# Hybrid decoder step on one core: modulation tables spread between the projections, old states scaled later, output projection with its SSD half first

**Profiler page.** How to read it: one execution, slowest core, us unless ns; L and a number is a source line. 1 busy time by engine, 2 the same in 40 slices (tenths; PEclk the granted TensorE clock), 3 DMA queues, 4 the chain that set the end, 5 groups by cost and what they waited for, 6 DMA issues and landing times.

```text
span 1229.4 us, 15464 instructions
## 1 busy us (share of the span) xinstructions
PE 1156.9 (94%) x6445; PEld 542.5 (44%) x6446; DVE 302.9 (25%) x667; ACT 153.0 (12%) x257; POOL 37.1 (3%) x47
## 2 busy tenths in 40 slices
PE   5998998959999999999999999999999999999996
PEld 3665646644535344342435343535253535344332
DVE  2345412361202021221212121212020202121143
ACT  1442230131000010100001000000000001010102
POOL 1033000200000000000000000000000000000000
PEclk9889996979899999999999999999999999999998
DMA  9582267079999999999999999999999999999991
GB/s 383 206 307 107 71 246 312 1 292 413 415 374 418 429 427 427 425 430 426 425 427 429 427 428 429 428 428 428 429 429 428 427 430 429 428 426 430 427 419 68
DMA packets 36627, 452.66 MB, mean 368 GB/s; under 512 B 3936, under 2 KB 6368, under 8 KB 6880
## 3 DMA queue, kind: packets, MB, share of 16 engines
q1 hardware_dynamic: 36256, 449.31, 86.9%
q0 software_dynamic: 320, 2.60, 0.5%
HBM read 447.99 MB, written 3.91 MB: 368 GB/s over the span
## 4 chain that ended last, share of the span: by engine, by line
PE 73%; DMA 21%; DVE 3%; ACT 2%; issue 1%; SPq 0%; DVEq 0%
PE ps L591 71%; DMA arena<-in_w_exp 19%; DMA arena<-in_w_front 2%; DVE arena L1332 2%; ACT arena L1251 1%; DMA arena<-in_xT 0%; PE ps L954 0%; PE ps L741 0%; SPq L507 0%; DVE arena L1738 0%; DVE arena L1338 0%; DVE arena L1736 0%; DVE arena L1717 0%; PE ps L876 0%; PE ps L759 0%
## 5 line engine op out<-in xcount | busy, mean ns | idle before, releaser
L591 PE MATMUL ps<-arena 128*64 128x512 f32 (+10 forms) x6200 | 1126.3, 526 | 61.9 <-DVE arena L1332 25.7
L591 PEld LDWEIGHTS ps<-arena 128*64 128x64 f32 (+5 forms) x6200 | 513.8, 150 | 663.2 <-issue 579.2
L1251 ACT ACTIVATE arena<-ps 128x1024 f32<-128x1024 f32 x46 | 45.5, 1022 | 533.5 <-PE ps L591 533.5
L1332 DVE TENSOR_TENSOR arena<-arena 128x1024 f32<-128x1024 f32 (+12 forms) x91 | 75.4, 846 | 58.2 <-ACT arena L1259 16.8
L1674 DVE TENSOR_SCALAR arena<-ps 128x1024 f32<-128x1024 f32 x15 | 18.3, 1223 | 267.0 <-PE ps L591 267.0
L1332 DVE TENSOR_TENSOR arena<-arena,ps 128x320 f32<-128x320 f32 (+2 forms) x116 | 57.0, 494 | 69.3 <-PE ps L591 64.3
L1682 DVE TENSOR_SCALAR arena<-ps 128x1024 f32<-128x1024 f32 x15 | 18.4, 1224 | 187.9 <-PE ps L591 187.9
L1259 ACT ACTIVATE arena<-arena 128x1024 f32<-128x1024 f32 x16 | 16.9, 1057 | 244.3 <-DVE arena L1674 229.1
L1667 DVE COPY arena<-arena 128x64 f32 (+3 forms) x32 | 5.0, 192 | 124.9 <-PE ps L591 124.9
L1332 DVE TENSOR_TENSOR arena<-ps,arena 128x64 f32<-128x64 f32 (+10 forms) x39 | 13.3, 355 | 62.2 <-PE ps L591 43.9
L1660 DVE TENSOR_SCALAR arena<-arena 128x64 f32<-128x64 f32 (+3 forms) x96 | 22.9, 302 | 0.0
(11 more groups left out here) (145 smaller groups left out, 176.2 us busy)
## 6 DMA issues: line engine op xcount, KB each, us to landing
arena<-in_w_exp SPq DMA_DIRECT2D x192, 2048.0 KB, 22.7
arena<-in_w_front SPq DMA_DIRECT2D x38, 1024.0 KB, 11.0
arena<-in_s0T SPq DMA_DIRECT2D x1, 2048.0 KB, 14.2
out_ssmsT<-arena POOLq DMA_DIRECT2D x1, 2048.0 KB, 7.7
arena<-in_xT SPq DMA_DIRECT2D x1, 1280.0 KB, 5.9
out_yT<-arena SPq DMA_DIRECT2D x4, 320.0 KB, 3.1
arena<-in_vec SPq DMA_DIRECT2D x1, 898.0 KB, 19.1
arena<-in_con SPq DMA_DIRECT2D x1, 551.0 KB, 14.8
```

Source lines behind the costliest of these rows:

```text
L591: return pe.matmul(o, l, r, start=start, stop=stop, skip_group_check=True)
L1251: A(moe[name].rearrange("p (a b) -> p a b", a=2), ps[:, bank:bank + 2, :], ACT.Copy).then_inc(done, 1)
L1332: return V.tensor_tensor(o, a, b, op)
```

**Starting point.**

- median of 3 runs: 1230.14 us (1229.13 to 1230.41)
- the profiled execution: its own time, its span: 1231.89 us, 1229.4 us
- TensorE busy: 1156.9 us (94%)
- VectorE, ScalarE, GpSimd busy: 302.9, 153.0, 37.1 us
- DMA over the span: 452.66 MB, 368 GB/s
- chain that ended last: TensorE 73%, DMA 21% (expert weights 19%, front weights 2%), VectorE 3%, ScalarE 2%
- 210 to 250 us: clock, DMA share: 1.00, 0.00
- 270 to 320 us: clock, DMA share, rate: 0.93, 1.00, 419 GB/s
- 185 to 203 us: clock, DMA share: 0.50, 1.01 to 1.04

**Reference program.**

```python
def layer(x, c, ssm0, conv0, lp):                       # 256 prompt tokens, 8 sequences of 8 sample tokens
    ada = (silu(c) @ lp['w_ada'] + lp['b_ada'])[:, None, :]
    sh_m, sc_m, gt_m, sh_f, sc_f, gt_f = split(ada, 6)  # six modulation tables, each (9, 1024)
    h = rmsnorm(x, lp['g_mix']) * (1.0 + sc_m) + sh_m
    mix, ssm_new, conv_new, v_rows = parallel_mixers(h, ssm0, conv0, lp)
    x = x + gt_m * mix
    h = rmsnorm(x, lp['g_ffn']) * (1.0 + sc_f) + sh_f
    x = x + gt_f * moe(h, lp)                           # 32 experts, three 1024 x 1024 float32 weights each

def parallel_mixers(h, ssm0, conv0, lp):
    u_a, v_a, z, xbc, dt_raw = split(h @ lp['w_in'])
    s_a = spatial_mix(rmsnorm(gelu(v_a)), ...)          # a block over each chunk of 128 tokens
    out_a = rmsnorm(gelu(u_a) * s_a)                    # first half of 512
    y, ssm_new = ssd(conv(xbc), softplus(dt_raw), ..., ssm0)
    out_b = rmsnorm(y * silu(z))                        # second half of 512, the SSD half
    return concatenate([out_a, out_b]) @ lp['w_out'], ssm_new, ...
```

**Modification.** The tables 3 to 5 (`SH_F`, `SC_F`, `GT_F`) take other places among the projections, in the order of the loads and on every engine: before they stood after z, after u and after u, now after v, after z and after u. The block weights of the spatial mix (`rep_mm`, `rep_read`) are made a little later on TensorE and VectorE. GpSimd waits for the normalised v rows before it scales the old states, no longer after. The units of the output projection are stored with the SSD half first, and TensorE waits for them one at a time in the first column, not for all four ahead of it. Some tables go through another PSUM bank.

```diff
-FRONT: "xbc" 4, "ada2" 4, "v" 2, "z" 2, "ada3" 4, "u" 2, "ada4" 4, "ada5" 4, "out" 4
+FRONT: "xbc" 4, "ada2" 4, "v" 2, "ada3" 4, "z" 2, "ada4" 4, "u" 2, "ada5" 4, "out" 4
-CATB_B = (0, 4, 6)
+CATB_B = (0, 1, 6)
@@ tensor
+            pe.wait_ge(xbc_line, 5)
+            ada_sums(GT_M, 7)
             pe.wait_ge(xbc_line, KC)
             ... rep_mm matmuls
-            ada_sums(GT_M, 7)
...
-            pe.wait_ge(gelu_done, 1)
+            pe.wait_ge(gelu_done, 3)
+            ada_sums(SH_F, 5)
             project("z", 0, ZB[0])
+            ada_turn(3, SH_F, 5)
...
-            pe.wait_ge(gelu_done, 2)
             project("z", 1, ZB[1])
-            pe.wait_ge(gelu_done, 3)
+            pe.wait_ge(ada_ready, 4)
             project("z", 2, ZB[2])
...
             pe.wait_ge(z_silu, 1)
-            ada_sums(SH_F, 2)
+            ada_sums(SC_F, 2)
             pe.wait_ge(y_read, NT)
             spatial(2)
-            ada_turn(3, SH_F, 2)
+            ada_turn(4, SC_F, 2)
...
             project("u", 0, UB[0])
-            pe.wait_ge(ada_ready, 4)
+            pe.wait_ge(ada_ready, 5)
             project("u", 1, UB[1])
             project("u", 2, UB[2])
             pe.wait_ge(z_silu, 2)
-            ada_sums(SC_F, 4)
-            pe.wait_ge(s_read, 1)
-            ada_sums(GT_F, 1)
+            ada_sums(GT_F, 4)
             pe.wait_ge(st1_ready, 1)
             pe.wait_ge(cat_ready, 1)
             turn_cat(0, CATB_B[0], 4, catb_tr)
-            ada_turn(4, SC_F, 4)
             pe.wait_ge(s_read, NT)
             turn_cat(2, CATB_B[2], 4, catb_tr)
-            ada_turn(5, GT_F, 1)
-            pe.wait_ge(ada_ready, 5)
             turn_cat(1, CATB_B[1], 4, catb_tr)
+            ada_turn(5, GT_F, 4)
...
-            for j in range(4):
-                landed(FIRST["out"] + j)
             for m in range(KC):
                 pe.wait_ge(catTb_ready, NT)
+                if m == 1:
+                    pe.wait_ge(ada_ready, 6)
...
                 for i in range(KC):
-                    k = i if m == KC - 1 else (i + 4) % KC
+                    k = (i + 4) % KC
+                    u = FIRST["out"] + i // 2
+                    if m == 0 and i % 2 == 0:
+                        landed(u)
                     if m == 0 and k == 0:
                         pe.wait_ge(catTa_ready, NT)
...
-            pe.wait_ge(ada_ready, 6)
@@ scalar, vector: copy_ada and ada_rows of tables 3 to 5, and the block weights, at the matching places
@@ gpsimd
             pool.wait_ge(decays, 1)
+            pool.wait_ge(v_ready, 1)
             ... s0T *= decay, four operations of 128 x 1024
-            pool.wait_ge(v_ready, 1)
@@ host: the units of w_out
-        return unit(a["w_out"][0], two, slice(0, D))
+        at = (2 * j + 4) % KC
+        return unit(a["w_out"][0], slice(at, at + 2), slice(0, D))
```

More of the change, by code:

```diff
@@ L163, in constants @@
     return out
-FRONT = [(name, j) for name, units in (("ada0", 4), ("ada1", 4), ("xbc", 4), ("ada2", 4), ("v", 2), ("z", 2), ("ada3", 4),
-                                       ("u", 2), ("ada4", 4), ("ada5", 4), ("out", 4)) for j in range(units)]
+FRONT = [(name, j) for name, units in (("ada0", 4), ("ada1", 4), ("xbc", 4), ("ada2", 4), ("v", 2), ("ada3", 4), ("z", 2),
+                                       ("ada4", 4), ("u", 2), ("ada5", 4), ("out", 4)) for j in range(units)]
 FIRST = {}
@@ L852, in _ @@
                 for i in range(KC):
-                    k = i if m == KC - 1 else (i + 4) % KC
+                    k = (i + 4) % KC
+                    u = FIRST["out"] + i // 2
+                    if m == 0 and i % 2 == 0:
+                        landed(u)
                     if m == 0 and k == 0:
                         pe.wait_ge(catTa_ready, NT)
-                    last = mm(ps[:, OUTB[m % 2], 0:T], unit(FIRST["out"] + k // 2)[:, k % 2, m * P:(m + 1) * P], catT[:, k, :],
-                              i == 0, i == KC - 1)
-                    if m == KC - 1 and k % 2 == 1 and k < KC - 1:
+                    last = mm(ps[:, OUTB[m % 2], 0:T], unit(u)[:, k % 2, m * P:(m + 1) * P], catT[:, k, :], i == 0, i == KC - 1)
+                    if m == KC - 1 and i % 2 == 1 and i < KC - 1:
                         last.then_inc(front_used, 1)
@@ L1205, in _ @@
             A(st0, ps[:, 7, :], ACT.Copy).then_inc(st0_ready, 1)
+            copy_ada(3, 5)
             root(2, ssv)
@@ L1208, in _ @@
                 through(ACT.Silu, zs, ZB, "z", t, z_silu, 3 + t)
-            copy_ada(3, 2)
+            copy_ada(4, 2)
             for t, (t0, n) in enumerate(TILES):
@@ L1221, in _ @@
                 through(ACT.Gelu, ug, UB, "u", t, gelu_done, 5 + t)
-            copy_ada(4, 4)
             for t, (t0, n) in enumerate(TILES):
@@ L1228, in _ @@
             ins.then_inc(cat_sq, 1)
-            copy_ada(5, 1)
             root(4, ss9[:, 0])
+            copy_ada(5, 4)
             for b in range(NSEQ):
@@ L1402, in _ @@
             dve.wait_ge(ld_vec, 16)
[L1403 to L1410, removed]
             dve.wait_ge(dt_exp, 1)
@@ L1526, in _ @@
             decay_sel(0)
+            dve.wait_ge(rep_mm, 1)
+            step(tt(w_sp, w_sp, wide(cn("upto"), 1, AH), ALU.mult))
+            for h in range(AH):
+                tt(wblk[0:TS, h, :].rearrange("p (b j) -> p b j", b=NSEQ), wide(ps[0:TS, 2, h * SL:(h + 1) * SL], 1, NSEQ),
+                   cn("upto_s", TS).rearrange("p (b j) -> p b j", b=NSEQ), ALU.mult)
+            for t in range(2):
+                V.tensor_copy(bsp[:, t, :], vc("b_sp"))
+            V.tensor_copy(bsp[0:TS, 2, :], ps[0:TS, 2, 64:64 + AH]).then_inc(rep_read, 1)
             ada_rows(GT_M, 7)
@@ L1546, in _ @@
             step(tt(heads(st1), heads(st0), wide(dec[:, 6 * H:7 * H], 2, HD), ALU.mult))
+            ada_rows(SH_F, 5)
             y_sum(2)
@@ L1554, in _ @@
                 add_bias(t)
-            ada_rows(SH_F, 2)
+            ada_rows(SC_F, 2)
             dve.wait_ge(cat_sq, 1)
@@ L1566, in _ @@
             turned(0, CATB_B[0], 4, catb_tr, 1, catTb_ready)
-            ada_rows(SC_F, 4)
             dve.wait_ge(cat_sq, 2)
@@ L1576, in _ @@
                 turned(t, CATB_A[t], 0, cata_tr, 1 + i, catTa_ready)
-            ada_rows(GT_F, 1)
+            ada_rows(GT_F, 4)
             gains(2, SC_F, "g_ffn")
```

**Predicted.** Expert weights flow at 413 to 430 GB/s, so only their start counts, set by the output projection. Savings 3.5 + 6 + 3 = 12.5 us, less about 0.5, give 1218.1 us, range 1212.5 to 1225.5 us in 8 of 10 cases.

**After the run.** Change in run time: -1.5%.

| | before | after |
|---|---|---|
| median | 1230.28 us (1229.13 to 1230.96, 4 runs) | 1210.94 us (1208.16 to 1212.56, 4 runs) |
| ratio | | 0.9851, 95% interval 0.9825 to 0.9877 |
| span of the profiled execution | 1229.4 us | 1206.3 us |
| TensorE starts on the output projection | 203.1 us | 180.0 us |
| wait of the fifth expert load | 72.8 us | 61.9 us |

The change takes 19.3 us off the median.

What follows compares the result with a forecast made beforehand.

Steps and rivals of the forecast that it cites:

- An earlier output projection moves the end by as much: Output projection, starting at 203.1 to 203.3 us: shifting its start moves the end equally, since loads and experts behind keep their order.
- The stall ahead of 119.7 us: TensorE waited 4.1 us for two VectorE products while GpSimd scales old states; scaling later was to save 3.5 us.
- One modulation table's sums instead of two behind the projection u: Behind u, the second table ended at 191.4 us through an 11.0 us load; one table there saves some 6 us.
- The turns between these sums and the projection: 191.4 to 203.1 us, clock 0.50: full clock saves up to 5 us, 3 counted, as the gated half's chain then limits.
- Output units that land late: At the output projection: units landing late were to take about 0.5 us off the gain.
- The way to the other side: z and u land late, each some 4 us plus 1.2 GHz; GpSimd slows VectorE behind v: 1234 us; slower over 0.2%: 0.05.

**Why the prediction named the right parts and came out too small.**

The main cause of the measured outcome is that the output projection starts earlier, and two parts of the change bring that about. GpSimd's later scaling of the old states is worth 7.9 us alone in the kernel before, and putting it back in the changed kernel costs 8.1 us. The order of the tables and output units is worth 10.3 us, and 10.1 us in the changed kernel with the scaling put back; by a second median of the changed kernel, 1209.40 us, it would be 11.8 us. Forecast was a gain of 12.0 us (3.5 for the scaling, 9 for the order, 0.5 taken off for late output units); measured are 19.3 us (1230.28 to 1210.94 us), and the time lies 1.6 us below the forecast range. Of the missing 7.3 us, about 4.4 are the scaling's and 1.8 the order's; the rest is no more than the 1.2 us between the medians of the kernel before in two sets of runs (1230.28 and 1229.08 us).

**An earlier output projection moves the end by as much: right to within 3.5 us.** The expert stream waits for the store of the sample states behind that projection. Over all eight traces the distance between the start of the projection and the end of the span varies by 3.5 us, while the start itself moves by 23 us:

| kernel | projection starts, us | span, us | difference |
|---|---|---|---|
| before | 203.1 | 1229.4 | 1026.3 |
| before, later scaling and block weights | 196.9 | 1221.2 | 1024.3 |
| before, later scaling | 191.7 | 1219.2 | 1027.5 |
| after, scaling put back | 190.9 | 1217.5 | 1026.6 |
| after, output units waited for together | 185.0 | 1209.7 | 1024.7 |
| after, block weights put back | 184.1 | 1211.8 | 1027.7 |
| after, second trace | 184.1 | 1208.3 | 1024.2 |
| after | 180.0 | 1206.3 | 1026.3 |

**The stall ahead of 119.7 us, for which 3.5 us were taken off: this is the step that failed, and by its size.** What it said of the wait was right: four GpSimd operations stretched VectorE's products and TensorE waited 4.10 us for them; with the scaling put back in the changed kernel the same 4.10 us returned. But the wait goes in full, not for 3.5 us, and the term had nothing for what follows it. In the 10 us behind the wait the granted clock was 0.66, 6.8 us at 1.2 GHz instead of 2.4 GHz, which costs half of that, 3.4 us. Those went with the wait and came back with it. Wait and clock make 7.5 us, the medians 7.9 to 8.1 us. The row with the low clock stood in the trace before; the forecast had looked at the clock only behind u.

The Trainium skill, TensorE: Matmul & The Clock Gate, section HAM oscillation, describes a loop that re-throttles after each wait for a DMA and pays half of the throttled time as penalty. The trace agrees with that half: 4.1 us of wait, 6.8 us at half clock, 3.4 us lost; the wait was for VectorE here.

What slows VectorE is seen in one line's products: 64x512 with both inputs in SBUF took 1.70 us beside GpSimd and 0.68 us without, and with one input in PSUM 0.68 us both times. The median of GpSimd's own four operations was 2.35 us beside VectorE and 1.90 us after the move. The Trainium skill, SBUF — State Buffer, section SBUF: two separate sides, says that a GpSimd operation that reads SBUF and a VectorE operation with two SBUF inputs need the same pair of ports: the one that starts first holds it for its whole instruction, and the other is blocked. The trace agrees on which VectorE operations suffer; how the two took turns within them was not looked at.

**One modulation table's sums instead of two behind the projection u, forecast 6 us: right.** Before, the sums of the last table took 10.4 us (180.95 to 191.36 us) with three waits for weights; four quarters of 1.07 us each are 4.3 us of it, which the moved table still costs elsewhere. The other 6.1 us are gone, as no sums wait for weights after.

**The turns between these sums and the projection, forecast 3 us: right in size, not quite for its reasons.** Before, they took 11.7 us at a clock of 0.50, so that full clock alone could save 5.9 us, where the forecast said up to 5. After, they take 6.7 us, in a second trace of the changed kernel 6.3 us (177.78 to 184.05 us). About 1.95 us of the difference is the turn of the moved table, which now runs earlier, so 3.1 to 3.5 us are saved. They don't run at full clock (0.82 from 173.3 to 180 us), and ScalarE and VectorE's chain for the gated half, which was to become the limit, costs one wait of 0.74 us.

**A term that the forecast did not have, 1.7 us.** The new order also takes away a stretch at low clock ahead of u. Busy time by stretch in the kernel before:

```profile
150.00:165.00 15.00, 15.00 (x79) 7.66 (x78) 4.62 (x13) 5.03 (x15) 0.00 (x0) 0.89 0.98 382
```

In the kernel after:

```profile
150.00:165.00 15.00, 15.00 (x51) 7.86 (x50) 3.63 (x11) 6.47 (x17) 0.00 (x0) 1.00 0.63 264
```

All three traces with the old order show 0.89 there and all five with the new order 1.00, with TensorE busy throughout; 15 us times 0.11 is 1.7 us. Together with 6.1 and 3.1 us that makes 10.9 us, beside the 10.1 to 10.3 us of the medians. Why the clock fell there stays open.

**Output units that land late, 0.5 us against: not seen.** In the changed kernel no operation waits for them. With all four weight units of the output projection waited for together ahead of its first column, the projection waited 1.94 us, and the median was 1212.86 us beside 1209.40 us. The waiting unit by unit hides that; it is worth between 1.4 us by the spans of the two traces and 3.5 us by the medians, whose intervals overlap.

**The way to the other side did not happen.** It was that the weights of z and u land too late and that GpSimd slows VectorE again behind v. TensorE is busy without a gap from 112 to 170 us in the kernel after, so both landed in time. GpSimd does overlap VectorE again, at 127.7 to 135.5 us: one product took 1.75 us where it had taken 0.69 us, and nobody waits for it.

**A part that was not forecast and is not there.** The first pair of traces also gave 3.2 us ahead of the first transposes of x (83.3 us before, 80.1 us after), which looks like the block weights of the spatial mix being made later. With the block weights put back in the changed kernel the time is 1210.72 us against 1210.94 us, and with them added to the later scaling in the kernel before it is 1221.20 us against 1221.14 us. The same changed kernel reached that point at 80.1 us in one trace and at 82.95 us in another. These 2.8 us would be most of the gap between the 23.1 us of the trace pair and the 19.3 us of the medians.

**What to carry to other kernels.**

Price a wait of TensorE together with the granted clock of the stretch behind it; here a wait of 4.1 us cost about 8 us. Where a GpSimd operation over SBUF runs beside VectorE products with both inputs in SBUF that TensorE is waiting for, move it to where VectorE has slack. Where loads are asked for by the release of slots, spread the work that releases many slots fast between work that releases few; here the DMA share was 0.00 from 170 to 175 us in the kernel before, and TensorE waited three times for weights from 180.95 to 191.36 us. Before a difference of 3 us in one pair of traces is given a cause, take a second trace of the same kernel.

**What the runs showed of the hardware that was not expected.**

TensorE's clock fell to 1.2 GHz without any wait. In the kernel before, from 72 to 83 us:

```profile
72.00:83.00 11.00, 11.00 (x70) 6.45 (x69) 4.80 (x21) 3.87 (x8) 3.02 (x8) 0.53 1.02 388
```

The same stretch in the kernel after:

```profile
72.00:83.00 11.00, 10.69 (x92) 6.42 (x92) 5.12 (x21) 6.26 (x14) 2.95 (x8) 0.84 1.05 384
```

TensorE is busy through 11.00 of 11.00 us there before, with narrow matmuls (8 columns, then table sums on 32 columns of the array), and yet is granted 0.53. How much of such a stretch is lost differs between executions of one program: from 70 to 88 us two traces of the changed kernel show 0.91 and 0.81. Its first four runs spread over 4.4 us (1208.16 to 1212.56 us), the shortest with a mean granted clock of 0.978 and the others with 0.973; in which stretches the others lost it no trace shows. Why the clock falls under such work was not tried.
